# Cache quarters by the hardware queue into three f32 stages, copied to bf16 by GpSimd; the weights' semaphore split in two

## What was changed

The loads of the 16 quarters move from GpSimd's queue to SyncE's hardware queue and keep f32. They land in three stages `cst` and `rst`, which lie where the MLP's tiles come later. GpSimd waits for a stage and copies it to its place in `V` and `krc` as bf16. SyncE loads a stage again when GpSimd has copied it out. The load of `wo_mla` moves ahead of the quarters, and `w_out_lru` gets a semaphore of its own, which TensorE waits for ahead of the first output mix.

```diff
+    stg_off = (s0, s0 + 5120, s0 + 11520)
+    t.cst = [nc.alloc_sbuf_tensor_at(f"cst{n}", [128, 8, 128], F32, offset=o) for n, o in enumerate(stg_off)]
+    t.rst = [nc.alloc_sbuf_tensor_at(f"rst{n}", [128, 8, 32], F32, offset=o + 4096) for n, o in enumerate(stg_off)]
...
 def setup_over(eng, s):
...
+    eng.wait_ge(s["s_cr"], 16)
...
 # TensorE
     def comb(i):
...
-                pe.wait_ge(s["d_wout"], 32)
+                pe.wait_ge(s["d_wout"], 16)
...
     def mix_mm(m):
+        pe.wait_ge(s["d_wlru"], 16)
...
     def fg_sample(tok, st, i):
         if tok == "k":
...
-            pe.wait_ge(s[f"d_V{n % 3}"], 16 * (n // 3 + 1))
+            pe.wait_ge(s["s_cq"], n + 1)
...
-            pe.wait_ge(s[f"d_kc{n % 3}"], 16 * (n // 3 + 1))
+            pe.wait_ge(s["s_cr"], n + 1)
...
 # GpSimd
     def start():
...
-        pool.wait_ge(s["s_win"], 8)
-        cache_load(0)
-        cache_load(1)
+        pool.wait_ge(s["s_win"], 6)
         pool.dma_start(out=t.wo_mla[:], ...).then_inc(s["d_wout"], 16)
-        cache_load(2)
-        pool.dma_start(out=t.w_out_lru[:], ...).then_inc(s["d_wout"], 16)
+        for n in range(3):
+            cache_copy(n)
+        pool.dma_start(out=t.w_out_lru[:], ...).then_inc(s["d_wlru"], 16)
...
-    def cache_load(n):
-        st, i, pl = n // 4, n % 4, quarter_place(n)
-        pool.dma_start(out=t.V[:, pl:pl + 8, 0:128], in_=t.cckv[st]...[i]).then_inc(s[f"d_V{n % 3}"], 16)
-        pool.dma_start(out=t.krc[:, n % 3, :, :], in_=t.ckr[st]...[i]).then_inc(s[f"d_kc{n % 3}"], 16)
+    def cache_copy(n):
+        pl, sl = quarter_place(n), n % 3
+        pool.wait_ge(s[f"d_cst{sl}"], 16 * (n // 3 + 1))
+        pool.tensor_copy(t.V[:, pl:pl + 8, 0:128], t.cst[sl][:]).then_inc(s["s_cq"], 1)
+        pool.wait_ge(s[f"d_rst{sl}"], 16 * (n // 3 + 1))
+        pool.tensor_copy(t.krc[:, sl, :, :], t.rst[sl][:]).then_inc(s["s_cr"], 1)
...
     def fg_sample(tok, st, i):
...
             pool.wait_ge(s["s_PV"], SBASE[st] + 4 * ((i - 5) // 4) + 4)
             if n + 3 < 16:
-                cache_load(n + 3)
+                cache_copy(n + 3)
...
 # SyncE
+    def cache_load(n):
+        st, i, sl = n // 4, n % 4, n % 3
+        if n >= 3:
+            sp.wait_ge(s["s_cr"], n - 2)
+        sp.dma_start(out=t.cst[sl][:], in_=t.cckv[st]...[i]).then_inc(s[f"d_cst{sl}"], 16)
+        sp.dma_start(out=t.rst[sl][:], in_=t.ckr[st]...[i]).then_inc(s[f"d_rst{sl}"], 16)
...
     def start():
...
         x_load(1)
         tab_load(1)
+        sp.wait_ge(s["s_win"], 8)
+        sp.wait_ge(s["s_tr"], 32)
+        sp.wait_ge(s["s_wqr"], 1)
+        for n in range(3):
+            cache_load(n)
...
     def fg_sample(tok, st, i):
-        pass
+        if tok == "k" and st == 0 and i == 0:
+            for n in range(3, 6):
+                cache_load(n)
+        if tok in ("u", "d") and i >= 5 and (i - 5) % 4 == 0:
+            n = 4 * st + (i - 5) // 4 + 6
+            if n < 16:
+                cache_load(n)
```

More of the change, by code:

```diff
@@ L364 @@
     "d_hp", "d_cp", "d_sth", "d_stc", "d_hs", "d_cs",
-    "d_V0", "d_V1", "d_V2", "d_kc0", "d_kc1", "d_kc2",
+    "d_cst0", "d_cst1", "d_cst2", "d_rst0", "d_rst1", "d_rst2", "d_wlru",
     "s_memset", "s_win", "s_tr", "s_trc", "s_prod", "s_prodc_dve", "s_prodc_act", "s_wqr", "s_lam", "s_sp", "s_gms",
@@ L380 @@
     "s_up", "s_rl", "s_hid", "s_wd", "s_ffcp", "s_ffsq", "s_ffsum", "s_ffstat", "s_yt",
-    "s_ktr", "s_krtr", "s_ktc", "s_krtc",
+    "s_cq", "s_cr", "s_ktr", "s_krtr", "s_ktc", "s_krtc",
     "own_act", "own_dve",
@@ L1400, in start @@
             pool.dma_start(out=t.Wi_bd[r0:r0 + 64, hd // 2, r0:r0 + 64], in_=t.w_i[hd]).then_inc(s["d_pool_const"], 16)
-        pool.wait_ge(s["s_win"], 8)
-        cache_load(0)
-        cache_load(1)
+        pool.wait_ge(s["s_win"], 6)
         pool.dma_start(out=t.wo_mla[:], in_=t.w_out[512:1024, :].rearrange("(h v) n -> v h n", v=64)).then_inc(s["d_wout"], 16)
-        cache_load(2)
-        pool.dma_start(out=t.w_out_lru[:], in_=t.w_out[0:512, :].rearrange("(c p) n -> p c n", p=128)).then_inc(s["d_wout"], 16)
+        for n in range(3):
+            cache_copy(n)
+        pool.dma_start(out=t.w_out_lru[:], in_=t.w_out[0:512, :].rearrange("(c p) n -> p c n", p=128)).then_inc(s["d_wlru"], 16)
     def comb(i):
         pass
-    def cache_load(n):
-        st, i, pl = n // 4, n % 4, quarter_place(n)
-        pool.dma_start(out=t.V[:, pl:pl + 8, 0:128], in_=t.cckv[st].rearrange("(q p b) r -> q p b r", q=4, p=128)[i]).then_inc(s[f"d_V{n % 3}"], 16)
-        pool.dma_start(out=t.krc[:, n % 3, :, :], in_=t.ckr[st].rearrange("(q p b) r -> q p b r", q=4, p=128)[i]).then_inc(s[f"d_kc{n % 3}"], 16)
+    def cache_copy(n):
[4 more added lines that the diff above has]
+        pool.tensor_copy(t.krc[:, sl, :, :], t.rst[sl][:]).then_inc(s["s_cr"], 1)
     def cast(n):
@@ L1478, in tab_load @@
         sp.dma_start(out=t.tabr[:, b % 2, :], in_=t.tab[b - 1 if b else NX]).then_inc(s[f"d_tabr{b % 2}"], 16)
+    def cache_load(n):
+        st, i, sl = n // 4, n % 4, n % 3
+        if n >= 3:
+            sp.wait_ge(s["s_cr"], n - 2)
+        sp.dma_start(out=t.cst[sl][:], in_=t.cckv[st].rearrange("(q p b) r -> q p b r", q=4, p=128)[i]).then_inc(s[f"d_cst{sl}"], 16)
+        sp.dma_start(out=t.rst[sl][:], in_=t.ckr[st].rearrange("(q p b) r -> q p b r", q=4, p=128)[i]).then_inc(s[f"d_rst{sl}"], 16)
     def kv_store(i, b):
```

## The computation

```python
# one layer; two parallel mixers, then an MLP, each between RMS norms
xn = rms_norm(x, g_pre_mix)
x_lru, gate, c_q, c_kv, k_r = split(xn @ w_in)
y_lru = rglru(causal_conv(x_lru)) * gelu(gate)
q = rms_norm(c_q, g_q) @ w_uq                 # 8 heads
ckv_new, krope_new = rms_norm(c_kv, g_kv), rope(k_r)
q_lat = q_nope @ w_uk
# running streams: 4096 cached frames each, then the 32 new ones
ckv_all   = concat([cache_ckv, ckv_new])      # (..., 4128, 128), f32 in memory
krope_all = concat([cache_krope, krope_new])  # (..., 4128, 32)
p = softmax((q_lat @ ckv_all.T + q_rope @ krope_all.T) * scale)
o_mla = (p @ ckv_all) @ w_uv
x = x + rms_norm(concat([y_lru, o_mla]) @ w_out, g_post_mix)
x = x + rms_norm(square(relu(rms_norm(x) @ w_up)) @ w_down)
```

## The kernel as it stood

| what | before |
|---|---|
| median of 3 runs | 1722.92 us (1718.07 to 1806.28) |
| the profiled execution's own time | 1731.35 us |
| its span on the slowest core (core 2) | 1729.6 us |
| spans of the 8 cores | 1704.8 to 1729.6 us |
| TensorE (PE) busy | 1350.0 us, 78% |
| ScalarE (ACT) busy | 852.6 us, 49% |
| VectorE (DVE) busy | 592.4 us, 34% |
| GpSimd (POOL) busy | 229.0 us, 13% |
| 16 DMA engines: hardware queue q1, software queue q0 | 36.6%, 12.8% of the span |
| software queue q0 | 22336 packets, 24.30 MB |

### Profiler output for the unedited kernel

How to read it: one execution, slowest core, us unless ns; L and a number is a source line. 1 busy time by engine, 2 the same in 40 slices (tenths; PEclk the granted TensorE clock), 3 DMA queues, 4 the chain that set the end, 5 groups by cost and what they waited for, 6 DMA issues and landing times.

```text
span 1729.6 us, 34806 instructions; the slowest of 8 cores (1704.8 to 1729.6 us)
## 1 busy us (share of the span) xinstructions
PE 1350.0 (78%) x11635; PEld 1007.7 (58%) x11792; DVE 592.4 (34%) x1267; ACT 852.6 (49%) x1846; POOL 229.0 (13%) x253
## 2 busy tenths in 40 slices
PE   3567745687678868997998798979997898899865
PEld 1445633466456646674766576747674676657653
DVE  3324144225523362444244324342324224331211
ACT  3356543335353545464546555656565646566110
POOL 2112110220021003100300030003000210003020
PEclk9768967889899989998999999989999999999957
DMA  7989999464334424542444244314432343316655
GB/s 196 127 87 123 121 108 165 119 166 159 102 119 155 138 87 142 167 130 76 155 157 131 80 140 149 113 66 147 147 115 81 110 134 99 114 42 151 211 197 193
DMA packets 96410, 225.69 MB, mean 130 GB/s; under 512 B 40560, under 2 KB 47344, under 8 KB 95728
## 3 DMA queue, kind: packets, MB, share of 16 engines
q1 hardware_dynamic: 73904, 199.16, 36.6%
q0 software_dynamic: 22336, 24.30, 12.8%
HBM read 235.99 MB, written 28.52 MB: 153 GB/s over the span
## 4 chain that ended last, share of the span: by engine, by line
PE 55%; DMA 12%; issue 11%; DVE 9%; ACT 9%; SPq 1%; ACTq 0%; DVEq 0%; POOL 0%; POOLq 0%
PE bank L742 14%; PE bank L760 10%; PE bank L657 6%; PE bank L674 5%; PE bank L656 4%; DMA wr<-wff_bf 4%; PE bankM L581 3%; PE bankM L515 3%; DMA w_out_lru<-w_out 3%; ACT rl L1022 2%; DMA stg_in<-w_in 2%; PE bankM L579 2%; DVE xc L1145 2%; DMA x<-xp_all 1%; DVE ff_sb L1382 1%
## 5 line engine op out<-in xcount | busy, mean ns | idle before, releaser
L984 ACT ACTIVATE PT<-bank 128x512 bf16<-128x512 f32 x576 | 337.3, 596 | 278.2 <-PE bank L657 223.1
L742 PE MATMUL bank<-xn2T,wr 128*128 128x256 bf16 (+1 forms) x2304 | 283.2, 282 | 60.0 <-ACT rl L1022 39.6
L760 PE MATMUL bank<-wr,hid 128*128 128x256 bf16 x2176 | 285.0, 278 | 36.6 <-DMA wr<-wff_bf 15.5
L742 PEld LDWEIGHTS bank<-xn2T,wr 128*128 128x128 bf16 x2304 | 223.3, 104 | 98.8 <-issue 72.9
L674 PEld LDWEIGHTS bank<-V,PT 128*128 128x128 bf16 x2176 | 173.3, 101 | 153.5 <-issue 44.4
L760 PEld LDWEIGHTS bank<-wr,hid 128*128 128x128 bf16 x2176 | 207.0, 100 | 74.8 <-issue 47.1
L674 PE MATMUL bank<-V,PT 128*128 128x129 bf16 x2176 | 219.3, 226 | 23.2 <-DVE oln L1251 21.7
L657 PE MATMUL bank<-qrT,krT 128*128 128x512 bf16 x544 | 214.4, 394 | 17.0 <-ACT PT L984 5.1
L1464 POOL TENSOR_TENSOR hid<-rl 128x512 bf16<-128x512 f32 (+1 forms) x144 | 147.7, 1026 | 426.7 <-ACT rl L1022 426.5
L1022 ACT ACTIVATE rl<-bank 128x512 f32<-128x512 f32 (+1 forms) x144 | 82.6, 573 | 228.8 <-PE bank L742 228.8
L656 PE MATMUL bank<-qlatT,KT 128*128 128x512 bf16 x395 | 156.4, 396 | 30.4 <-ACT PT L984 26.9
(11 more groups left out here) (177 smaller groups left out, 1814.4 us busy)
## 6 DMA issues: line engine op xcount, KB each, us to landing
wr<-wff_bf SPq DMA_DIRECT2D x288, 512.0 KB, 3.8
x_in<-xp_all SPq DMA_DIRECT2D x33, 512.0 KB, 3.8
wff_bf<-w_ffn POOLq DMA_DIRECT2D x16, 1024.0 KB, 16.2
x<-xp_all SPq DMA_DIRECT2D x16, 512.0 KB, 4.5
y_own<-ff_sb SPq DMA_DIRECT2D x16, 512.0 KB, 2.8
stg_in<-w_in SPq DMA_DIRECT2D x8, 720.0 KB, 5.4
V<-cckv POOLq DMA_DIRECT2D x16, 256.0 KB, 7.5
ckv_p<-kv_f SPq DMA_DIRECT2D x33, 64.0 KB, 1.6
```

What stands on the lines that cost most here:

```text
L742: ins = pe.matmul(bank[F][:, f2 * n:(f2 + 1) * n], t.wr[c % 3][:, ch, f2 * 128:(f2 + 1) * 128], t.xn2T[:, ch, 0:n], start=ch == 0, stop=ch ...
L760: ins = pe.matmul(bank[F][:, tt * 256:(tt + 1) * 256], t.hid[:, fc, tt * 128:(tt + 1) * 128], t.wr[c % 3][:, fc % 8, :], start=fc == 0 and ...
L984: act.activation(t.PT[u % 3][:, 0:n], src, AF.Exp, scale=ATTN_SCALE).then_inc(s["s_P"], 1)
```

## On the chip

The kernel needs nearly the same time, 0.44% less.

| | before | changed |
|---|---|---|
| median time, 20 runs each | 1723.85 us | 1716.18 us |
| ratio, 95% interval | | 0.9956 (0.9939 to 0.9973) |
| profiled execution: its time | 1731.35 us | 1715.96 us |
| its span, slowest core | 1729.6 us (core 2) | 1714.2 us (core 1) |
| software queue q0 | 22336 packets, 12.8% | 3392 packets, 8.4% |

What follows compares the result with a forecast made beforehand. The prediction took TensorE's stops for transfers in the sample stage as the bound: 15.5 + 14.3 + 2.0 = 31.8 us, less 4 for the start, plus 4 for casts, about 32 us gained; 1691 us, range 1668 to 1714.

Steps and rivals of the forecast that it cites:

- The sum of the stops: TensorE in the sample stage: waits of 15.5 us at W_comb, 14.3 and 2.0 at cache quarters, together 31.8 us.
- The reason given for the stops: Sample stage: TensorE stops for transfers while DMA engines move only 87 to 127 GB/s, against 196 in the first slice.
- The next quarter already lies in its stage: Cache quarters: the next is loaded when its place comes free, so a 7.5 us landing becomes a copy.
- The estimate of 5 us for a quarter in f32: Cache loads: a quarter of 640 KB lands in 5 us, judged from 720 KB of stg_in in 5.4.
- The 4 us for the start: Start of the sample stage: 4 us taken off because first quarters start later and share the engines with wo_mla.
- The 4 us added for lighter casts: MLP's first weights: a lighter software queue ends their casts earlier, gaining 4 us of the 12.4 they cost.
- The copies: GpSimd: 16 copies of 1024 columns, 1 to 2 us each, about 30 us with the smaller ones, off the path.
- The risk: SyncE stands at each quarter, x loads and stores queue behind; three 15 us stops give about 1735 us.
- the rest shifts as a whole: Behind the sample stage: bound by TensorE's own order, so it should shift as a whole; no size given.

## Afterwards

### Why the prediction was wrong

The main cause: one store of 24 KB (conv_s, the convolution's last three inputs of the running streams) in 2048 pieces of 12 bytes held up the transfers that TensorE waited for, before the change and after it. The change moved the cache loads into the very queue where that store stands, so quarter 3 (the fourth, counted from 0) still came late. With the values first gathered by GpSimd, so that the store left in 128 pieces of 192 bytes, and nothing else touched, the changed kernel took 1700.84 us (ratio to before 0.9855, interval 0.9839 to 0.9871) instead of 1716.18 (0.9956).

**The sum of the stops was the step that failed.** The prediction added 15.5 us at W_comb, 14.3 and 2.0 us at the cache quarters, 31.8 in all, because all were stops of one in-order engine. They were stops, but not independent ones: the quarter that TensorE needs next was not there either when W_comb's wait ended. When, in the kernel before, W_comb's wait alone was narrowed to the half it reads, that stop went, the fourth quarter's transposes began at 99.5 us, as before (100.2, mean over cores), a stop of 16.4 us in the mean stood there instead, and the time was 1.0021 of before (0.9998 to 1.0044). So the largest term, 15.5 us, was worth nothing by itself. A stop is worth what lies between its end and the next thing that is not there.

**The reason given for the stops was incomplete.** The prediction noted that the DMA engines moved only 87 to 127 GB/s while TensorE stopped, but named nothing that held them back. The page's own row of their busy share, in tenths by slice, has them busy at 8 or 9 tenths in those slices, so they were not idle:

```profile
DMA  7989999464334424542444244314432343316655
```

The profile of before had the other row: the 24 KB store that took 41.4 us to land, and behind it an issue that took 17.9 us. With that store alone made dense, the kernel before took 1707.94 us (ratio 0.9900, 0.9863 to 0.9936); the stop at W_comb fell from a mean of 16.1 us to 3.1, and w_out_lru, in the software queue, landed in 28.9 us instead of 47.9. The Trainium skill's page "DMA: Bandwidth & Descriptors" (Issuing engines are not separate DMA queues) says that DMAs started by different engines run on the same 16 DMA engines and interleave; this case agrees, since a store of the hardware queue moved a landing of the software queue by 19 us. The same page of the Trainium skill (Rules for kernel authors) says that a transfer whose last dimension isn't contiguous becomes one descriptor per element and should be rearranged; the row does not name this case, in which the last dimension is contiguous but three values long, and the trace shows one packet of 12 bytes for each run of three, 2048 of them, which went when the store was made dense.

**"The next quarter already lies in its stage" held except where it mattered.** From quarter 4 on TensorE waits for no quarter in the changed kernel. Quarter 3 was issued at a mean of 75.5 us, behind the store and the block of x, was copied at 92.2, and TensorE stopped for 3 to 13 us on seven cores. On the eighth a stop of 11.6 us stands just ahead, for which the profile names nothing that ended it. The estimate of 5 us for a quarter in f32 was low too: the latent part alone landed after a median of 9.6 us. With the loads of quarters 3 to 5 issued ahead of the store the copy came at 76.6 us and the time was 1708.37 us (0.9924).

**The 4 us for the start was nearly the right size, by another way.** The prediction had the first quarters start late and share the engines with wo_mla. The first quarter's transposes came 5.2 us later (64.3 against 59.1), but the quarters did not do it: the earlier load of wo_mla did, by holding up what the first norm waits for. VectorE, changed kernel on core 1 (start us, us, operation, idle before and releaser):

```profile
48.08 0.75 DVE L1098 TENSOR_SCALAR xs<-x_in,stat 128x1024 bf16<-128x1024 f32 x1 [4.08 <-DMA gkv<-g_kv]
```

With wo_mla issued two weight pieces later the first step came back to 60.1 us. That run also lost the change's gain (1.0001), because the block of x behind the store then took 21.4 us to issue in place of 8.4, and the fourth quarter's step came at 99.4 us.

**The 4 us added for lighter casts did not come.** The prediction expected the lighter software queue to end the casts of the MLP's weights earlier. TensorE's waits for these weights up to 700 us were 15.0 us before and 15.9 us after, as means over the cores.

**The copies held.** They were put at 1 to 2 us each and off the path; they took 1.04 us for the latent and 0.40 for the key, 16 of each, 23 us together, and on the path lay the one of the late quarter (1.05 us). Core 1:

```profile
L1421 POOL CAST V<-cst x16: 1034/1040/1041, 55.5 to 190.6; 128x1024 bf16<-128x1024 f32 x16
```

**The risk was named the wrong way round.** It had loads of x standing behind the quarters on SyncE; what cost time was quarters standing behind a load of x and a store.

**That the rest shifts as a whole held.** The stage's end moved by 10.2 us in the profiled executions and the first MLP product by 11.0, and no later stage took it back. The medians differ by 7.7 us; the profiled execution of before was itself 7.5 us over its median, so single executions carry some us of noise.

The account by stops, means over the cores: before, 16.1 + 10.4 + 1.4 = 27.9 us at W_comb, latents and keys; after, 7.1 us at quarter 3 and 2.6 us without a releaser; 5.2 us lost at the start. That is 27.9 - 9.7 - 5.2 = 13.0 us, against 10.2 at the stage's end. Set beside the forecast: its 31.8 was read on the slowest core, 9.7 us of stops stayed, the start cost 5.2 in place of 4, and the 4 us of the casts did not come; the last 2.8 us are not accounted for. With the store dense in both kernels the difference is smaller still: the stops that remain in the kernel before are 8.3 us, less 5.2 at the start gives 3.1, and the stage's end differs by 3.3 us (189.8 and 186.5).

Open: why the pieces slow their neighbours. They lay spread over 29 to 34 us in the kernel before, but their own times add up to only 2.3 to 3.7 us of each of the 16 engines; while they were under way, the 2 KB packets of w_out took more than twice as long as with the dense store.

### What to carry to other kernels

Before you add up stops of one in-order engine, ask of each what would be missing a moment later; stops that lie over the same late transfers are worth one of them. Before you move loads into another queue, read that queue's own order and look in the list of transfers for a small one with a long landing: a store in pieces of a few bytes can cost its neighbours, though nothing waits for the store itself, and one small copy that makes it dense was worth more here than the whole move.

### What the runs showed of the hardware that was not expected

A 24 KB store in pieces of 12 bytes landed after 31.7 us (changed, core 1) and 41.4 us (before, core 2), and the next block of x issued on its queue took 2.4 to 19 us to issue in the changed kernel (0.34 us on all cores with the store dense, which then landed in 7.1 to 10.3 us). The store seems to hold up TensorE's instructions as well. Ahead of a score product three cores of the changed kernel have a stop of 4.4 to 11.6 us with no releaser in the profile, as on core 0:

```profile
PE bank L710 <- issue: 11.6, 1, 11.6
```

The page lists a queue of kind "instruction", apart from those of the kernel's transfers:

```profile
q8 instruction: 102, 1.67, 0.4%
```

Eleven such stops of over 3 us stand in the profiled executions of the eight kernels, eight cores each: three in the changed kernel, two in the kernel before with W_comb's wait narrowed, six with wo_mla later; none with a dense store. All eleven lie at the same place of TensorE's program, and in each a 16 KB packet of that queue landed while TensorE stood there, 0.7 to 3.9 us before it went on. With the dense store, in either kernel, the packet had landed on every core before TensorE came to the place. That TensorE waited for its own instructions is read from this agreement; no run changed that alone.
